# Waits by PSUM bank between mixed experts, and norms lowered quarter by quarter, in a two-block fp32 transformer kernel

## The diff under test

In the mixed experts: a small expert's U stage begins when the last output that used its own bank (pm 3) has been taken, not the last output of all; its D stage no longer waits at its start for the next gate (pm 2) or, for the third small expert, for the fourth's hidden row (pm 3), but only before the output that writes that bank, and the last two D stages take the banks in the opposite order. The high and low parts of the fourth large expert's hidden rows get memory of their own and are made right after its U stage instead of after the third large expert's D stage. In norms 0, 2 and 3: scaling and lowering alternate by half quarters and quarters, and the first unit waits for each quarter. At the end of the hybrid layer: the last fold writes gp 1 in place of pm 4, and its result is added, squared and merged in two parts.

```diff
--- before.py
+++ after.py
@@ -87,7 +87,7 @@
 
 MOE = _moe_halves()
 MOE_AT = {v: n for n, v in enumerate(MOE)}
-assert MOE[MOE_AT["D", EPG - 2, 3, 1] + 1][1] >= EPG
+assert MOE[MOE_AT["U", EPG - 1, 3, 1] + 1][1] >= EPG
 THIRD_AFTER = [("U", 2 * EPG), ("U", 2 * EPG + 1), ("U", 2 * EPG + 2), ("G", 3 * EPG - 1)]
 DRAM_AT = {"G": 0, "U": 4, "D": 8}
 DENSE = EPG
@@ -301,6 +301,7 @@
         hg = [v.rearrange("p (a k c) -> p a k c", a=2, k=KT) for v in (yflat[:, 0:4096], yflat[:, 4096:8192], hflat[:, 0:4096])]
         hg_st = yflat[:, 0:2048].rearrange("p (k c) -> p k c", k=KT)
         ST_AC = {(what, i): 4 * i + k + 1 for i in range(EPG) for k, what in enumerate(("gate_high", "silu", "up_high", "low_in"))}
+        out_bank = [pm[:, 3 - d % 2, :] if d < 8 else pm[:, 2 + d % 2, :] for d in range(4 * EPG)]
         ST_DV = {}
         for kind, e, q, half_ in MOE:
             i = e - EPG
@@ -312,7 +313,7 @@
                     ST_DV[name] = len(ST_DV) + 1
         he_st = yflat[:, 2048:3072].rearrange("p (a b c) -> p a b c", a=2, b=4)
         he_hi, he_lo = yflat[:, 8192:9216], yflat[:, 9216:10240]
-        hed_hi, hed_lo = [v.rearrange("p (b c) -> p b c", b=4) for v in (he_hi, he_lo)]
+        he_halves = [(he_hi, he_lo)] * (EPG - 1) + [(yflat[:, 3072:4096], yflat[:, 11008:12032])]
         hes_hi, hes_lo = [v.rearrange("p (a b c) -> p a b c", a=2, b=4) for v in (he_hi, he_lo)]
         selT = yflat[:, 10240:11008].rearrange("p (j c) -> p j c", j=3)
         yg_hi, yg_lo = hflat[:, 4096:6144], hflat[:, 6144:8192]
@@ -521,10 +522,12 @@
 
             def first_unit(k, u, n):
 
-                for hf_ in range(2):
-                    pe.wait_ge(sem("s_hlo"), 4 * n + 2 * hf_ + 2)
+                for q in range(4):
+                    hf_, cut = q // 2, q % 2 * SUB // 2
+                    pe.wait_ge(sem("s_hlo"), 4 * n + q + 1)
                     half(gp[:, k, 0:S], 2 * u + hf_, 0, 0, h_hi, h_lo, [SUB * hf_ + t for t in range(SUB)],
-                         [hf_ == 0 and t == 0 for t in range(SUB)], [hf_ == 1 and t == SUB - 1 for t in range(SUB)])
+                         [hf_ == 0 and t == 0 for t in range(SUB)], [hf_ == 1 and t == SUB - 1 for t in range(SUB)],
+                         (cut, cut + SUB // 2))
 
             def transposes(pairs, s):
                 for o, i_ in pairs:
@@ -818,8 +821,9 @@
                 half(o, sub, 0, 0, h_hi, h_lo, [SUB * hf_ + t for t in range(SUB)],
                      [hf_ == 0 and t == 0 for t in range(SUB)], [hf_ == 1 and t == SUB - 1 for t in range(SUB)])
 
-            def down(sub, k, o):
-
+            def down(sub, e, k, o):
+
+                hed_hi, hed_lo = [v.rearrange("p (b c) -> p b c", b=4) for v in he_halves[e]]
                 pe.wait_ge(s_lo, sub + 1)
                 if k >= 2:
                     pe.wait_ge(sem("s_me_dn"), k - 1)
@@ -953,7 +957,7 @@
                 elif kind == "U":
                     column(sub, k, (gp[:, 2, :], pm[:, 4, :])[q // 2][:, q % 2 * S:(q % 2 + 1) * S])
                 else:
-                    down(sub, 8 * e + 2 * q + k, pm[:, k, :])
+                    down(sub, e, 8 * e + 2 * q + k, pm[:, k, :])
                 if k == 0:
                     return
                 if (kind, e) == ("G", 0) and q < 2:
@@ -983,18 +987,19 @@
                 elif kind == "U":
                     if first and i:
                         pe.wait_ge(sem("s_st_dv"), ST_DV["halves", i - 1])
-                        pe.wait_ge(sem("s_st_dv"), ST_DV["out", 4 * (i if i < EPG - 1 else i - 1) - 1])
+                        pe.wait_ge(sem("s_st_dv"), ST_DV["out", 4 * (i if i < EPG - 1 else i - 1) - 2])
                     stacked(sub, k, pm[:, 3, :], hg_st, 4 * q, 0, KT - 1)
                 else:
                     d = 4 * i + q
                     if first:
                         pe.wait_ge(sem("s_st_dv"), ST_DV["halves", i])
-                        pe.wait_ge(sem("s_st_dv"), ST_DV["gate", min(i + 1, EPG - 1)])
-                        if i == EPG - 2:
-                            pe.wait_ge(sem("s_st_dv"), ST_DV["hidden", EPG - 1])
+                    if k == 0 and d in (1, 5, 8):
+                        pe.wait_ge(sem("s_st_dv"), ST_DV["gate", (d + 7) // 4 - 1 if d < 8 else EPG - 1])
+                    if k == 0 and d == 9:
+                        pe.wait_ge(sem("s_st_dv"), ST_DV["hidden", EPG - 1])
                     if d >= 2 and k == 0:
                         pe.wait_ge(sem("s_st_dv"), ST_DV["out", d - 2])
-                    stacked(sub, k, pm[:, 3 - d % 2, :], he_st[:, e % 2, :, :], 0, 0, 3)
+                    stacked(sub, k, out_bank[d], he_st[:, e % 2, :, :], 0, 0, 3)
                     if (e, q, k) == (2 * EPG - 2, 2, 1):
                         turned_small(2 * EPG - 1)
 
@@ -1203,9 +1208,10 @@
             pe.wait_ge(s_evac[1], EV_SC[1] - 6)
             pe.wait_ge(s_evac[2], EV_SC[2])
             for w in range(6):
+                if w == 5:
+                    pe.wait_ge(s_evac[1], EV_SC[1] - 5)
                 fold2(DN_H, w, lambda q: (gp[:, 1, :], gp[:, 2, :], pm[:, 0, :], pm[:, 1, :], pm[:, 2, :], gp[:, 0, :], pm[:, 3, :],
-                                          pm[:, 4, :])[q])
-            pe.wait_ge(s_evac[1], EV_SC[1])
+                                          gp[:, 1, :])[q])
             norm_sum(3)
 
 
@@ -1514,7 +1520,7 @@
             def high_large(e):
 
                 act.wait_ge(sem("s_me_he2"), e + 1)
-                A.activation(he_hi, hef, ACT.Copy).then_inc(sem("s_me_hhi"), 1)
+                A.activation(he_halves[e][0], hef, ACT.Copy).then_inc(sem("s_me_hhi"), 1)
 
             def high_small(e):
 
@@ -1565,7 +1571,7 @@
             for n, (kind, e, q, k) in enumerate(MOE):
                 j = e // EPG - 1
                 split(2 * U_MOE + n + RING)
-                if n and MOE[n - 1] == ("D", EPG - 2, 3, 1):
+                if n and MOE[n - 1] == ("U", EPG - 1, 3, 1):
                     high_large(EPG - 1)
                 if k == 0:
                     continue
@@ -1761,8 +1767,14 @@
                 chain.turn(3, turn2, i)
             for w, (first, count) in enumerate(FOLD2):
                 fold2(DN_H, w)
+                if w == 5:
+                    act.wait_ge(sem("s_rt_in"), 4)
+                    square(12, 2)
                 act.wait_ge(s_evac[1], EV_SC[1] - 5 + w)
-                square(first, count)
+                if w == 5:
+                    square(14, 2)
+                else:
+                    square(first, count)
             split(2 * U_SC + 2)
 
             def project(u0, ev):
@@ -1835,29 +1847,37 @@
             def norm(n, gain, last=False, mid=None):
                 dve.wait_ge(sem("s_nrs"), n + 1)
 
-                def scaled(q):
-                    for kt in range(4 * q, 4 * q + 4):
+                def scaled_blocks(first, end):
+                    for kt in range(first, end):
                         ins = V.scalar_tensor_tensor(hf[:, kt, :], x[:, kt, :], vecs[:, gain + kt:gain + kt + 1], n_rs, ALU.mult,
                                                      ALU.mult)
-                    ins.then_inc(sem("s_hf"), 1)
+                        if kt % 4 == 3:
+                            ins.then_inc(sem("s_hf"), 1)
+
+                def scaled(q):
+                    scaled_blocks(4 * q, 4 * q + 4)
 
                 def lowered(q):
                     dve.wait_ge(sem("s_hhi"), 4 * n + q + 1)
                     lower(h_lo[:, 4 * q:4 * q + 4, :], h_hi[:, 4 * q:4 * q + 4, :], hf[:, 4 * q:4 * q + 4, :], sem("s_hlo"))
 
                 scaled(0)
-                scaled(1)
                 if last:
+                    scaled(1)
                     scaled(2)
                     scaled(3)
                     return
+                scaled_blocks(4, 6)
                 lowered(0)
+                scaled_blocks(6, 8)
+                scaled_blocks(8, 10)
                 lowered(1)
+                scaled_blocks(10, 12)
                 if mid is not None:
                     mid()
-                scaled(2)
-                scaled(3)
+                scaled_blocks(12, 14)
                 lowered(2)
+                scaled_blocks(14, 16)
                 lowered(3)
 
             def bc(ap, n):
@@ -2268,7 +2288,7 @@
             def low_large(e):
 
                 dve.wait_ge(sem("s_me_hhi"), e + 1)
-                lower(he_lo, he_hi, hef, sem("s_me_he"))
+                lower(he_halves[e][1], he_halves[e][0], hef, sem("s_me_he"))
 
             def low_small(e):
 
@@ -2323,17 +2343,17 @@
                     ys = y_st[:, q * 512:(q + 1) * 512]
                     dve.wait_ge(s_sub, 2 * U_MOE + MOE_AT[kind, e, q, 1] + 1)
                     if i == 0:
-                        V.tensor_copy(ys, pm[:, 3 - k % 2, :]).then_inc(sem("s_st_dv"), 1)
+                        V.tensor_copy(ys, out_bank[k]).then_inc(sem("s_st_dv"), 1)
                     else:
```

(19 more changed lines are left out.)

## The program it belongs to

```python
def rms_norm(x, g, eps=NORM_EPS):
    xf = x.astype(jnp.float32)
    y = xf * lax.rsqrt(jnp.mean(xf * xf, axis=-1, keepdims=True) + eps)
    return (y * g.astype(jnp.float32)).astype(x.dtype)

def hier_moe(h, ...):                      # 16 experts in 4 groups, D_EXPERT = 512
    ...
    for e in range(N_EXPERTS):
        he = jax.nn.silu(t @ w_e_gate[e]) * (t @ w_e_up[e])
        y = y + combine[:, e:e + 1] * (he @ w_e_down[e]).astype(f32)
    return y.reshape(B, S, D).astype(h.dtype)

# first block:  x += [dsa_mixer | rwkv7_mixer](rms_norm(x)) @ w_out;  x += hier_moe(rms_norm(x))
# second block: x += hybrid_layer(rmsnorm(x));  x += shortconv_layer(rmsnorm(x));  rmsnorm(x)
```

## Baseline

| what | value |
|---|---|
| time, median of 3 runs | 3223.19 us (3222.93 to 3225.08) |
| profiled execution: its own time | 3226.01 us |
| profiled execution: span | 3224.2 us |
| TensorE (PE) busy | 3004.9 us, 93% |
| VectorE (DVE) busy | 2087.7 us, 65% |
| ScalarE (ACT) busy | 1535.5 us, 48% |
| mean granted TensorE clock | 0.975 |
| DMA | 548.16 MB, mean 170 GB/s |

### Its profile

One profiled execution on the slowest core, in us unless ns is written; L12 is line 12 of the kernel. 1 busy time (PEld: TensorE's weight loads), 2 busy tenths in 40 slices (PEclk: granted clock), 3 DMA queues, 4 the chain that ended last, 5 costly groups with the idle time before them and its releaser, 6 DMA issues.

```text
span 3224.2 us, 57006 instructions
## 1 busy us (share of the span) xinstructions
PE 3004.9 (93%) x22340; PEld 2796.3 (87%) x22340; DVE 2087.7 (65%) x2928; ACT 1535.5 (48%) x2106; POOL 88.0 (3%) x113
## 2 busy tenths in 40 slices
PE   6989999987998888999799999999997899999998
PEld 6978888875987777777699999999996899999998
DVE  5766666665476667888767766776675555555544
ACT  4444444433354455677645544544453444444443
POOL 0000000000000000000000000000001000000000
PEclk9999999997999999999899999999998899999999
DMA  5433333311587777899544444444452455555554
GB/s 194 147 95 121 117 120 120 119 59 52 150 260 232 241 247 259 313 328 347 194 133 144 148 143 140 152 148 143 146 158 83 150 181 178 181 181 181 179 181 137
DMA packets 232518, 548.16 MB, mean 170 GB/s; under 512 B 17280, under 2 KB 99456, under 8 KB 232320
## 3 DMA queue, kind: packets, MB, share of 16 engines
q1 hardware_dynamic: 230240, 539.54, 51.5%
q0 software_dynamic: 1936, 5.64, 0.7%
q10 hardware_dynamic: 144, 0.19, 0.0%
HBM read 540.05 MB, written 2.10 MB: 168 GB/s over the span
## 4 chain that ended last, share of the span: by engine, by line
PE 63%; issue 26%; DVE 8%; ACT 3%; POOL 0%; DVEq 0%; ACTq 0%; POOLq 0%
PE gp L489 17%; PE gp L490 17%; PE gp L491 17%; PE pm L553 3%; DVE arena L2008 2%; PE pm L541 2%; DVE w_lo L1816 1%; ACT w_hi L1252 1%; DVE arena L1840 1%; PE pm L531 1%; DVE h_both L1828 0%; PE pm L1178 0%; POOL arena L417 0%; PE pm L656 0%; PE pm L737 0%
## 5 line engine op out<-in xcount | busy, mean ns | idle before, releaser
L1816 DVE TENSOR_TENSOR w_lo<-stage,w_hi 128x1024 fp32r<-128x1024 f32 x1018 | 1234.8, 1223 | 700.6 <-ACT w_hi L1252 690.7
L1252 ACT ACTIVATE w_hi<-stage 128x1024 fp32r<-128x1024 f32 x1018 | 1063.7, 1055 | 838.1 <-PE gp L491 620.9
L489 PE MATMUL gp<-h_both,w_hi 128*128 128x256 f32 x4432 | 1298.3, 293 | 50.2 <-DVE h_both L1828 24.0
L490 PE MATMUL gp<-h_both,w_hi 128*128 128x256 f32 x4432 | 1259.8, 284 | 0.0
L491 PE MATMUL gp<-h_both,w_lo 128*128 128x256 f32 x4432 | 1259.0, 284 | 0.0
L489 PEld LDWEIGHTS gp<-h_both,w_hi 128*128 128x128 f32 x4432 | 855.9, 193 | 75.3 <-DVE h_both L1828 26.4
L490 PEld LDWEIGHTS gp<-h_both,w_hi 128*128 128x128 f32 x4432 | 856.6, 193 | 3.3 <-issue 1.7
L491 PEld LDWEIGHTS gp<-h_both,w_lo 128*128 128x128 f32 x4432 | 855.4, 193 | 0.0
L489 PE MATMUL gp<-y_both,w_hi 128*128 128x256 f32 x978 | 285.7, 292 | 18.3 <-issue 7.3
L490 PE MATMUL gp<-y_both,w_hi 128*128 128x256 f32 x978 | 279.8, 286 | 0.0
L491 PE MATMUL gp<-y_both,w_lo 128*128 128x256 f32 x978 | 279.5, 286 | 0.0
(11 more groups left out here) (507 smaller groups left out, 3533.6 us busy)
## 6 DMA issues: line engine op xcount, KB each, us to landing
stage<-in_stream SPq DMA_DIRECT2D x1018, 512.0 KB, 4.3
x<-in_x SPq DMA_DIRECT2D x4, 512.0 KB, 6.6
arena<-c POOLq DMA_DIRECT2D x16, 128.0 KB, 2.3
out<-arena SPq DMA_DIRECT2D x4, 512.0 KB, 2.6
arena<-in_lora POOLq DMA_DIRECT2D x8, 192.0 KB, 2.9
arena<-arena POOLq DMA_DIRECT2D x16, 64.0 KB, 2.5
c<-in_c POOLq DMA_DIRECT2D x1, 896.0 KB, 4.9
c<-in_c SPq DMA_DIRECT2D x1, 704.0 KB, 13.3
```

What stands on the lines that cost most here:

```text
L489: T.matmul(o, w_hi[:, slot, w], hi[:, k, :], start=first[t], stop=False)
L490: T.matmul(o, w_hi[:, slot, w], lo[:, k, :], start=False, stop=False)
L1252: A.activation(w_hi[:, slot, :], stage[:, k, :], ACT.Copy).then_inc(s_hi, 1)
L1816: V.tensor_tensor(w_lo[:, slot, :], stage[:, sub % SLOTS, :], w_hi[:, slot, :].bitcast(F32), ALU.subtract).then_inc(s_lo, 1)
```

## On the chip

Faster: a run takes 1.0% less time than it did.

The changed kernel takes 3189.53 us (median of 4 runs, 3187.61 to 3191.75) against 3223.06 us for the kernel before, measured beside it: a ratio of 0.9895, 95% interval 0.9878 to 0.9912, or 33.5 us less. The forecast was 3202 us with a range of 3192 to 3213, so the direction was right and the size was not.

The account below looks back on a forecast made before the run. TensorE was taken to bound the kernel, held back by single waits, not throughput. Terms: -25.3 (waits) -3 (clock) +6 (w_lo) +2 (norms) -0.7 (merge) = -21; 3223.2 - 21 is 3202 us, range 3192 to 3213.

Parts of the forecast that it names:

- Which waits would go: Mixed experts, TensorE: six waits removed, for gates, a hidden row, outputs and the fourth large expert's lowering, together 25.3 us.
- What the waits for w_lo would take back: Mixed experts: VectorE loses the pauses in which it filled the ring of three halves, so w_lo waits grow; 6 us lost.
- The clock: Mixed experts: clock granted at 0.93; if it dips after such waits, fewer of them give back 3 us more.
- The norms and the last merge: Three norms lose 2 us in all; the finer last merge at the hybrid layer's end saves about 0.7 us.
- 0.6 us lost per norm: Each of three norms: last lowering ends about 2.4 us later, fewer matmuls following save about 1.8 us; 0.6 us lost.

## Afterwards

### Why the prediction was wrong in size and right in direction

**The main cause of the 33.5 us.** Six waits of TensorE in the mixed experts are gone, and the clock no longer falls behind them. The stretch went from 358.2 to 327.2 us, 31.0 us less, and the edits in the mixed experts alone, with norms and merge as before, took 3191.68 us against 3223.73 us (32.0 less). Another 1.5 us come right behind the stretch, where the packed experts start: 3.4 us at the half clock are gone there too. The rest, 1.0 us, is within what the runs differ by.

**Which waits would go: right.** The forecast named two waits for a gate (7.8 us), one for a hidden row (4.8), two for outputs (4.5 and 4.2) and one for the fourth large expert's lowering (4.0), 25.3 us, and read the first five as waits for a bank that the next matmuls do not touch, and the last as one for work that can be done earlier. In the changed kernel none of them is left, not even in part: at each of the six places one matmul follows the other within 0.23 us. What the five waited for is done by the time the bank's own turn comes, and the lowering is done before its down stage.

**What the waits for w_lo would take back: near.** The forecast took 6 us off, as VectorE loses the pauses in which it filled the ring of split weights. The waits for w_lo (the low part of the weights, which VectorE makes) grew from 18.0 to 21.7 us. By difference the give-back is 5.4 us (25.3 + 11.1 - 31.0, where 11.1 is the clock's share, below); 3.7 of it are these waits, 0.7 is a new wait that the profile puts down to issue, and no row shows the other 1.0. So the sum is near the 6 us, but a third of it has not been shown to be waits for w_lo.

**The clock: the step that failed.** The forecast saw a granted clock of 0.93 in one window and put in 3 us for it. With TensorE kept busy by unused matmuls during the same six waits, which stayed as long as they were (27.1 us, 27.4 before), the stretch fell from 358.2 to 347.1 us and the kernel to 3211.44 us from 3223.73 us. The clock was worth 11.1 us in the stretch, not 3, and those 8 us are nearly the whole of the 8.7 us by which this stretch beat its forecast of 22.3. With the 3.4 us of half clock right behind the stretch, which the forecast did not count either, it was 12.7 us. The trace of the kernel before held enough for a better figure: the window of 50 us that the forecast used lost 0.07 x 50 = 3.5 us to the clock by itself, and the windows from 950 to 1280 us had 0.93, 0.97, 0.97, 0.97, 0.93 and (80 us long) 0.94, together 16 us of lost clock, part of it while TensorE was idle anyway. So 3 us is less than the loss of one window, for a stretch of seven times its length. After a wait of 4.45 us the matmuls of 256 columns took 0.41 us in place of 0.28 and came every 0.21 us in place of 0.12, until 4.4 us after the engine had work again.

The Trainium skill, page "TensorE: Matmul & The Clock Gate", section "What's actually happening", says that a gate ahead of the array passes half of the clock's pulses while the engine shows little activity. The trace agrees: the level falls to 1.2 GHz (0.50) in five of the six idle waits and 0.8 us behind the other, and is full through waits of the same length with matmuls in them.

**The norms and the last merge: right in mechanism, and too small for the medians.** The change scales and lowers a norm's blocks in finer turns. The forecast had the first quarter 1.5 us earlier, the last lowering 2.4 us later because its rounding on ScalarE (1.06 us) is no longer hidden, and 0.6 us lost per norm. VectorE's timeline of norm 3 in the changed kernel (start, us, instruction, idle time before it in brackets) bears this out:

```profile
2470.88 2.47 DVE L1852 SCALAR_TENSOR_TENSOR arena<-x,vecs,arena 128x256 f32<-128x256 f32 x6 [0.98 <-ACT arena L1282]
2473.67 1.22 DVE L1840 TENSOR_TENSOR h_both<-arena,h_both 128x1024 fp32r<-128x1024 f32 x1 [0.33 <-ACT h_both L1292]
...
2481.10 0.88 DVE L1852 SCALAR_TENSOR_TENSOR arena<-x,vecs,arena 128x256 f32<-128x256 f32 x2
2483.10 1.23 DVE L1840 TENSOR_TENSOR h_both<-arena,h_both 128x1024 fp32r<-128x1024 f32 x1 [1.12 <-ACT h_both L1292]
```

The first quarter is lowered 4.0 us after the norm's start (5.6 for the first half before), the last 13.45 us after it (11.1 before: 2506.04 to 2517.17), and the new idle 1.12 us ahead of the last lowering is the exposed rounding. In time, norm 0 came out 1.0 us shorter, norm 2 1.5 us longer and norm 3 0.8 us longer, together 1.3 us longer where 2 were forecast, and with the norms and the merge changed alone the kernel took 3224.24 us, ratio 1.000 (0.999 to 1.001). In norm 0 the gain is again the clock, which the forecast did not count there: before, after 1.98 us of idling, most of the second half ran with matmuls of 0.41 us, and with quarters they took 0.28. The merge in two parts brought the 0.7 us forecast for it: TensorE's two waits there are 5.1 and 1.1 us before, 4.4 and 1.0 us after.

**The sum.** Forecast in the mixed experts: -25.3 (waits) - 3 (clock) + 6 (w_lo) = -22.3. Measured: -25.3 - 11.1 + 5.4 = -31.0. Right behind them another 1.5 us went with the seventh half-clock stretch, which had no term in the forecast. For the norms and the merge, +1.3 was forecast; the starts of the matmuls give about +0.6 (1.3 less 0.7), and the medians show no difference.

### What to carry to other kernels

A wait of a few microseconds on a busy TensorE is to be priced at its length and the half-clock work behind it: here 25.3 us of waits in six pieces cost another 11.1 us, and 12.7 with what lay right behind the stage. Read that part off the granted clock over the whole stage that holds the waits, not off one window. And in a ring of PSUM banks, each stage should wait for the last reader of the bank that it is about to write, at the instruction that writes it; "all outputs done" at the head of a stage cost 4.2 and 4.5 us here.

### What the runs showed of the hardware beyond what was expected

- Unused matmuls made a kernel faster: 102 more of them took 12.3 us off (3211.44 against 3223.73 us), since they kept the clock at its full level through waits that stayed. Where a wait can't be removed, this is a way to pay less for it.
- The granted clock differs from run to run in a stretch that no edit touched. Between 190 and 830 us it lay at its lower level for 47.8 us in the profile of the kernel before, 41.0 in that of the changed one, and 30.7 in that of the kernel with the norms and the merge changed alone. In that last profile the matmuls behind the stretch start 7.9 us earlier for it than before, by their starts set side by side, and its span is 3216.7 us although the kernel's median is 3224.24 us. The span of a single profile is therefore no measure of an edit worth a few microseconds; the length of one stage is a better one, and the mixed experts took 358.2 us in both.
- A short wait was not always followed by the half clock. The wait of 2.3 us for w_lo ahead of the packed experts stands in all of these kernels; a stretch of 3.4 us at the lower level begins within 0.3 us of its end in the kernel before and in the changed kernel with the fourth large expert's lowering put back late, and none does in the changed kernel or in the one with unused matmuls. From the first packed matmul on, the next 48 us were 1.3 to 1.6 us longer with it.
